# Shorter search steps, raw gate products copied by VectorE, and the sigmoid behind the reload, in an eight-core sparse attention and gMLP layer

## The chip, the cores and the metric

The kernel runs on all eight cores of one Trainium2 chip, one launch, without communication between the cores. Core c works for batch row c // 4 of the prompt and for sample c. The time is the device time of the slowest core in microseconds (us). Each core has TensorE (matrix products, PE in the profile, with PEld its weight loads), VectorE (DVE), ScalarE (ACT), GpSimd (POOL) and SyncE (SP), which run their own instruction streams and meet at semaphores.

## What is computed

One layer with two mixers, for a prompt of 2 x 4096 tokens and eight single sample tokens. Cut to what matters:

```python
h = rmsnorm(x) @ w_in            # split into q, k, v, q_idx, w_idx, k_idx, z_a, u, v_b, z_b, g_a, g_b
# mixer A: sparse attention
score = einsum(relu(q_idx . k_idx), w_idx)       # 16 index heads of 128, causal
idx   = top_k(score, 256)                        # per query
o_a   = softmax(q . k[idx]) @ v[idx]             # 8 heads, 2 kv heads
# mixer B: chunked gMLP
o_b   = gelu(u) * (tril(W_s) layernorm(gelu(v_b)) + b)
# merge
y_a = (o_a * silu(z_a)) @ w_proj_a ;  y_b = (o_b * silu(z_b)) @ w_proj_b
y   = rmsnorm(x + (sigmoid(g_a) * y_a + sigmoid(g_b) * y_b) @ w_out)
```

## The kernel before

Each core owns eight blocks of 128 query tokens, one in each stretch of 512 keys, so that block i attends to 512 (i + 1) keys. It runs these stages in order: the normalised input and k, v, k_idx of all 4096 tokens (to about 220 us), the query projections with the sample's search beside them (to 433), then index blocks and attention blocks with gate units in between (to 1065), the gMLP part, the u and z_b projections, 16 rounds of branch projections with the merge, and the output projection.

**Index and attention blocks.** TensorE runs index block 0, index block 1, two early gate units, attention 0, index block 2, attention 1, index block 3, and so on. Index block i has 8 (i + 1) pairs: `idx_scores` (line 907 on) multiplies index queries by keys into two banks, ScalarE's relu (line 1320) writes them out, and `idx_sum` adds them with the head weights into bank 4, one group of 512 keys per eight pairs. ScalarE copies each finished group into `accs` (`score_copy`, line 1373). The last group of block i is copied behind the first exp of attention i - 1 where `ahead(i - 1)` holds (attention 3 to 6), since there TensorE computes two tiles of attention scores ahead of the last `idx_sum`; before these it waits for `mask_dve` of i - 1. In the other cases it waits for the mask ahead of the attention block.

**The search.** VectorE finds for every query the 256th largest score by halving an interval 16 times. `setup(i)` takes the largest and smallest score over all keys (lines 1785 to 1799), adds the causal penalty, and calls `bracket`. `iterate(i, k)` counts the scores at or above the middle `TC[k]` (line 1805, one pass over all 512 (i + 1) keys, then the read of the accumulator) and derives the next middle in two dependent operations of one column (lines 1808 and 1810). `mask(i)` subtracts the last half interval (line 1816) and writes 0 or -1 for every key (line 1820); TensorE adds the mask, times 30000, to the attention scores. After mask(i) VectorE does setup(i + 1) and, between the normalisations of attention i (lines 1827 and 1832) and the copies of its transposed output (line 1838), a few steps of search i + 1 (`before_norm`); the others follow, up to 16.

**Gate units.** A unit is the projection of 128 columns (for g_a, f = 0 to 15, or z_a, f = 16 to 23) for the core's 1024 tokens and the sample: 48 matmuls, in three thirds of 352, 352 and 321 columns in three banks. Index block i gets `units[i]` of them, `units = [0, 1, 2, 1, 2, 2, 3, 3]`, and `steps_at` spreads the matmuls evenly over the pairs from the third to the last but one. Units 1 and 2 are run whole ahead of attention 0, and units 16 to 23 ahead of attention 7. ScalarE writes each third out as tanh(x / 2) into one staging buffer, `stgf` (`third_out`, line 1349), behind a wait for the spill of the same third of the unit before; SyncE spills it to DRAM (line 512). A third's bank is used again one unit later, behind `fill_act`.

**The merge.** In each of 16 rounds SyncE reloads one g_a unit from DRAM (line 536), VectorE adds 1 and multiplies by y_a (line 1954), ScalarE computes sigmoid(g_b) from the bank (line 1448), VectorE multiplies that by y_b (line 1962) and adds the two with the factor 1/2 (lines 1965 and 1968).

All queues run in the order in which they are written, by hand; every wait is a semaphore against a constant.

## Time and profile before

| | us |
|---|---|
| median of 3 runs | 1593.94 (lowest 1593.45) |
| the profiled execution | 1592.17 |
| its span on the slowest core, 6 | 1591.1 (the cores: 1579.9 to 1591.1) |
| busy in the span | TensorE 1494.7, VectorE 869.6, ScalarE 752.0, GpSimd 158.3 |

The profile is one execution; a line number is a line of the kernel before. TensorE's matmuls are pipelined, and their ends are modelled, so its busy share is no measure of how near it is to its peak.

### The profile page before, as it was taken

What the parts mean: (1) busy time and instruction counts of PE and PEld (TensorE: products, weight loads), DVE (VectorE), ACT (ScalarE), POOL (GpSimd) and SP (SyncE); (2) the same over time, 40 slices, a digit from 0 to 9 for tenths busy, and PEclk for the clock granted to TensorE, in tenths of its full rate; (3) what the DMA queues carried; (4) which work ended last, traced back from release to release, by engine and by line L of the source; (5) the groups of instructions that cost most, each with busy time, mean ns of one, the idle gap of its engine ahead of it and who ended that gap; (6) DMA issues with size and microseconds to landing.
All of it is one profiled execution on the core that took longest, in us unless ns stands there. A gap on an engine that the chain in (4) does not pass through costs nothing.

```text
span 1591.1 us, 30187 instructions; the slowest of 8 cores (1579.9 to 1591.1 us)
## 1 busy us (share of the span) xinstructions
PE 1494.7 (94%) x10866; PEld 857.0 (54%) x10866; DVE 869.6 (55%) x1543; ACT 752.0 (47%) x1234; POOL 158.3 (10%) x315
## 2 busy tenths in 40 slices
PE   4999989999997979999999999999999999999997
PEld 2666656666643434435344356664666666666443
DVE  3887730015775788889878889626310222332334
ACT  3766622210166779799899993474221100000212
POOL 1232231100010000000000000101000111110000
PEclk9999999999999989999999999999999999999999
DMA  8898736743243211111120213931344888884542
GB/s 187 270 270 249 216 69 95 117 75 59 38 73 62 45 27 27 28 31 25 32 50 6 54 23 64 166 105 27 66 72 76 128 150 154 151 146 82 185 152 113
DMA packets 46369, 157.73 MB, mean 99 GB/s; under 512 B 6393, under 2 KB 13068, under 8 KB 39951
## 3 DMA queue, kind: packets, MB, share of 16 engines
q0 software_dynamic: 28032, 89.68, 32.9%
q1 hardware_dynamic: 18194, 66.13, 13.4%
q8 instruction: 92, 1.51, 0.4%
q14 instruction: 51, 0.42, 0.1%
HBM read 197.17 MB, written 29.38 MB: 142 GB/s over the span
## 4 chain that ended last, share of the span: by engine, by line
PE 80%; DVE 8%; DMA 4%; issue 3%; ACT 3%; POOL 0%; DVEq 0%; ACTq 0%; SPq 0%; POOLq 0%
PE psall L876 36%; PE psall L744 7%; PE psall L916 6%; DVE arena L1805 5%; PE psall L1204 5%; PE psall L1064 4%; PE psall L967 4%; PE psall L1047 4%; PE psall L1048 4%; PE psall L1122 3%; PE psall L932 2%; PE psall L716 2%; PE psall L745 2%; DMA arena<-wkvki 2%; ACT arena L1320 1%
## 5 line engine op out<-in xcount | busy, mean ns | idle before, releaser
L876 PE MATMUL psall<-arena 128*128 128x352 bf16 x3984 | 607.8, 309 | 4.7 <-DVE arena L1578 1.7
L876 PEld LDWEIGHTS psall<-arena 128*128 128x128 bf16 x3984 | 380.4, 98 | 188.2 <-issue 5.8
L1805 DVE TENSOR_SCALAR_CACHE_REDUCE arena<-arena 128x512 uint8<-128x512 f32 (+7 forms) x128 | 334.3, 2611 | 14.6 <-DVE arena L1810 0.5
L1320 ACT ACTIVATE arena<-psall 128x1024 bf16<-128x1024 f32 x288 | 282.3, 1033 | 23.6 <-PE psall L916 20.3
L916 PE MATMUL psall<-arena 128*128 128x512 bf16 x576 | 172.9, 384 | 17.5 <-ACT arena L1320 14.2
L1338 ACT ACTIVATE arena<-psall 128x512 bf16<-128x512 f32 x288 | 170.4, 597 | 39.3 <-PE psall L1048 22.5
L744 PE MATMUL psall<-arena 128*128 128x512 bf16 x512 | 145.3, 384 | 10.6 <-ACT arena L1258 7.2
L967 PE MATMUL psall<-arena 128*128 128x352 bf16 (+1 forms) x672 | 140.9, 312 | 0.0
L1064 PEld LDWEIGHTS psall<-arena 128*128 128x128 bf16 x1152 | 87.8, 98 | 74.9 <-issue 13.4
L1047 PE MATMUL psall<-arena 128*128 128x512 bf16 x288 | 113.4, 394 | 11.9 <-ACT arena L1349 7.1
L1064 PE MATMUL psall<-arena 128*128 128x129 bf16 x1152 | 113.3, 221 | 2.6 <-ACT arena L1338 1.6
L745 PE MATMUL psall<-arena 128*128 128x128 bf16 x512 | 113.0, 221 | 0.0
L1048 PE MATMUL psall<-arena 128*128 128x512 bf16 x288 | 112.2, 389 | 0.0
L1204 PE MATMUL psall<-arena 128*128 128x512 bf16 x512 | 110.9, 379 | 0.0
L1448 ACT ACTIVATE arena<-psall 128x352 f32<-128x352 f32 (+1 forms) x48 | 18.4, 456 | 193.1 <-PE psall L876 193.0
L1962 DVE TENSOR_TENSOR arena<-psall,arena 128x352 f32<-128x352 f32 (+1 forms) x48 | 21.7, 507 | 147.6 <-PE psall L876 147.6
L967 PEld LDWEIGHTS psall<-arena 128*128 128x128 bf16 x672 | 55.6, 98 | 66.0 <-issue 29.9
L744 PEld LDWEIGHTS psall<-arena 128*128 128x128 bf16 x512 | 50.5, 99 | 73.8 <-issue 18.6
L916 PEld LDWEIGHTS psall<-arena 128*128 128x128 bf16 x576 | 46.3, 97 | 74.0 <-issue 57.6
L1204 PEld LDWEIGHTS psall<-arena 128*128 128x128 bf16 x512 | 50.0, 98 | 60.5 <-issue 0.8
L1491 DVE SCALAR_TENSOR_TENSOR arena<-arena 128x2048 bf16<-128x2048 f32 (+1 forms) x33 | 77.6, 2351 | 5.5 <-DVE arena L1487 5.2
L639 POOL DMA_DIRECT2D arena<-wfm x24 | 13.1, 546 | 560.8 <-PE psall L967 435.4
(290 smaller groups left out, 1425.3 us busy)
## 6 DMA issues: line engine op xcount, KB each, us to landing
arena<-x_all SPq DMA_DIRECT2D x40, 1024.0 KB, 8.2
arena<-wfm POOLq DMA_DIRECT2D x80, 512.0 KB, 6.4
arena<-spill_g SPq DMA_DIRECT2D x16, 512.5 KB, 8.9
arena<-wout POOLq DMA_DIRECT2D x16, 512.0 KB, 9.1
y_own<-arena POOLq DMA_DIRECT2D x8, 1024.0 KB, 4.2
spill_g<-arena SPq DMA_DIRECT2D x32, 176.0 KB, 3.8
knew<-arena POOLq DMA_DIRECT2D x32, 128.0 KB, 6.1
vnew<-arena POOLq DMA_DIRECT2D x32, 128.0 KB, 6.7
```

The costliest lines, as they stand in the source:

```text
L744: pe.matmul(ps[bKV][:, 0:512], lhsT=htb3[:, c, :], rhs=Wk3[:, c, 0:512], start=(c == 0), stop=(c == 15))
L745: ins = pe.matmul(ps[bKI][:, 0:128], lhsT=htb3[:, c, :], rhs=Wk3[:, c, 512:640], start=(c == 0), stop=(c == 15))
L876: ins = pe.matmul(ps[banks[t]][:, 0:SPL[t + 1] - SPL[t]], lhsT=w_c, rhs=src_c[:, SPL[t]:SPL[t + 1]], start=first, stop=last)
L916: ins = pe.matmul(ps[pa + u][:, 0:512], lhsT=qiT[:, t8 * 128:(t8 + 1) * 128], rhs=kiT_all[:, cols], start=True, stop=True)
L967: ins = pe.matmul(ps[unit_banks(f)[t]][:, 0:SPL[t + 1] - SPL[t]], lhsT=w3[:, c, :], rhs=hT3[:, c, SPL[t]:SPL[t + 1]], start=(c == 0), stop ...
L1047: pe.matmul(ps[bk][:, 0:512], lhsT=kT3[:, g, kb * 128:(kb + 1) * 128], rhs=qT3[:, 4 * g:4 * g + 4, tok], start=True, stop=False)
L1048: pe.matmul(ps[bk][:, 0:512], lhsT=negm[:, kb * 128:(kb + 1) * 128], rhs=identB4, start=False, stop=True).then_inc(att_pe.sem, att_pe.up(( ...
L1064: ins = pe.matmul(acc, lhsT=pt[:, u * 128:(u + 1) * 128], rhs=v4[:, kb, g, 0:129], start=(kb == 0 and u % 2 == 0), stop=(kb == nkb - 1), s ...
L1204: ins = pe.matmul(ps[banks[gi]][0:nparts, 0:512], lhsT=lhs_fn(c), rhs=v3(wo[gi][c // 4], 4)[:, c % 4, :], start=(c == 0), stop=(c == 15))
L1320: act.activation(out=Rb[n % 4], in_=psall[:, pa * 512:(pa + 2) * 512], func=AF.Relu).then_inc(idx_act.sem, idx_act.up(n))
L1338: act.activation(out=PT[n % 3], in_=ps[sbank(i, n - anum[(i, 0, 0)])][:, 0:512], func=AF.Exp, scale=SCALE).then_inc(att_act.sem, att_act.u ...
L1805: v = done(dve.tensor_scalar(out=jnk3[:, 0:span], in0=accs[i % 2][:, 0:span], scalar1=TC[:, k:k + 1], scalar2=None, op0=ALU.is_ge, op1=ALU ...
```

## The change

It has five parts:

- **Search step.** `iterate` first makes both candidates for the next middle (`nxt`, from a table of plus and minus half intervals), then counts with the start value 0.5 - 256, so that the result is at least 0.5 or at most -0.5, and picks the candidate by min and max in one operation. For that the scores are held times 2^-40 (`UNIT`).
- **Bracket and setup.** The bracket takes three dependent operations fewer. For i > 0 one reduction over the earlier keys gives 256 maxima, and their least and greatest replace the second long reduction. The last group goes from bank 4 to `accs` in one operation of VectorE, with the penalty; ScalarE's copy of it is gone, and TensorE waits for `score_dve` in its place.
- **Gate units.** Units 0 to 15 are spilled as raw products. Units 0 to 2 are still copied by ScalarE; the 13 units 3 to 15 are copied by VectorE (`raw_out`), in `search_and_fill`, between the steps of search i, for the thirds of index block i + 1. `iterate_to` there stops at 15 steps until the last third is out.
- **Staging.** Unit 2 has a staging buffer of its own, `stge`, and its copies don't wait for the spill of unit 1.
- **Merge.** ScalarE applies the sigmoid to the reloaded g_a unit, ahead of that of g_b, and VectorE waits for it; its two operations lose their constants.

The lines that change, without their context:

```diff
+UNIT = 2.0 ** -40
...
+    stge = buf(128.5, 4 * (TOK + 1), F32)
-    HK = bs[:, 0:NIT + 1]
-    TC = bs[:, 32:32 + NIT + 2]
+    STEP = bs[:, 0:2 * NIT].rearrange("p (k s) -> p k s", s=2)
+    TC = bs[:, 32:32 + NIT + 1]
+    nxt = bs[:, 52:54]
-    tmpc = bs[:, 65:66]
-    rmin2 = bs[:, 68:69]
-    lo0 = bs[:, 69:70]
...
+    def unit_stage(f):
+        return stge if f == early_unit + 1 else stgf
...
+    def by_dve(f):
+        return first_unit[2] <= f < tail_unit
+    def filled(f, t):
+        return fill_dve if by_dve(f) else fill_act
...
-                sp.wait_ge(fill_act.sem, fill_act.at((f, t)))
-                sp.dma_start(out=spill_g[f][:, SPL[t]:SPL[t + 1]], in_=stgf[:, SPL[t]:SPL[t + 1]]).then_inc(out_sp[t].sem, out_sp[t].up(f))
+                sp.wait_ge(filled(f, t).sem, filled(f, t).at((f, t)))
+                sp.dma_start(out=spill_g[f][:, SPL[t]:SPL[t + 1]], in_=unit_stage(f)[:, SPL[t]:SPL[t + 1]]).then_inc(out_sp[t].sem, out_sp[t].up(f))
...
-                pe.wait_ge(score_act.sem, score_act.at(gn - 1))
+                if kg == 0:
+                    pe.wait_ge(score_dve.sem, score_dve.at(i - 1))
+                else:
+                    pe.wait_ge(score_act.sem, score_act.at(gn - 1))
...
-                    pe.wait_ge(fill_act.sem, fill_act.at((f - 1, t)))
+                    pe.wait_ge(filled(f - 1, t).sem, filled(f - 1, t).at((f - 1, t)))
...
+            if kb == 0 and g == 1 and i + 1 < OWN:
+                pe.wait_ge(score_dve.sem, score_dve.at(i + 1))
-                pe.wait_ge(fill_act.sem, fill_act.at((f - 1, 2)))
+                pe.wait_ge(filled(f - 1, 2).sem, filled(f - 1, 2).at((f - 1, 2)))
...
-                if t[1:] == (0, 0) and ahead(i):
-                    score_copy(i + 1, i + 1)
-            if f >= 1:
+            if f >= 1 and f != early_unit + 1:
-            act.activation(out=stgf[:, SPL[t]:SPL[t + 1]], in_=ps[unit_banks(f)[t]][:, 0:SPL[t + 1] - SPL[t]], func=AF.Tanh, scale=0.5).then_inc(
+            act.copy(out=unit_stage(f)[:, SPL[t]:SPL[t + 1]], in_=ps[unit_banks(f)[t]][:, 0:SPL[t + 1] - SPL[t]]).then_inc(
...
-            act.copy(out=accs[i % 2][:, kg * 512:(kg + 1) * 512], in_=ps[4][:, 0:512]).then_inc(score_act.sem, score_act.up(gn))
+            act.activation(out=accs[i % 2][:, kg * 512:(kg + 1) * 512], in_=ps[4][:, 0:512], func=AF.Copy, scale=UNIT).then_inc(
+                score_act.sem, score_act.up(gn))
...
-                    for f, t in thirds_done(i, 8 * kg + j - 2):
+                    if i == 1:
+                        for f, t in thirds_done(i, 8 * kg + j - 2):
+                            third_out(f, t)
+            if i == 1:
+                for m in (8 * i + 6, 8 * i + 7):
+                    for f, t in thirds_done(i, m):
-            for m in (8 * i + 6, 8 * i + 7):
-                for f, t in thirds_done(i, m):
-                    third_out(f, t)
-            if not (i >= 1 and ahead(i - 1)):
-                score_copy(i, i)
...
+            act.wait_ge(in_ga[cb % 2].sem, in_ga[cb % 2].at(cb))
+            act.activation(out=gA[cb % 2], in_=gA[cb % 2], func=AF.Sigmoid).then_inc(ga_act.sem, ga_act.up(cb))
...
-            v = done(dve.tensor_scalar(out=w0, in0=w0, scalar1=float(2.0 ** -10), scalar2=1e-3, op0=ALU.mult, op1=ALU.add))
-            dve.wait_ge(self_dve.sem, v)
-            v = done(dve.tensor_tensor(out=lo0, in0=rmin, in1=w0, op=ALU.subtract))
-            dve.wait_ge(self_dve.sem, v)
-            v = done(dve.tensor_tensor(out=w0, in0=rmax, in1=lo0, op=ALU.subtract))
-            dve.wait_ge(self_dve.sem, v)
-            v = done(dve.tensor_scalar(out=HK, in0=pow2[:, 0:NIT + 1], scalar1=w0, scalar2=None, op0=ALU.mult))
-            dve.wait_ge(self_dve.sem, v)
-            v = done(dve.tensor_tensor(out=TC[:, 0:1], in0=lo0, in1=HK[:, 0:1], op=ALU.add))
+            v = done(dve.tensor_scalar(out=w0, in0=w0, scalar1=float(1.0 + 2.0 ** -10), scalar2=1e-3 * UNIT, op0=ALU.mult, op1=ALU.add))
+            dve.wait_ge(self_dve.sem, v)
+            done(dve.tensor_scalar(out=bs[:, 0:2 * NIT], in0=halving.rearrange("p k s -> p (k s)"), scalar1=w0, scalar2=None, op0=ALU.mult))
+            v = done(dve.scalar_tensor_tensor(out=TC[:, 0:1], in0=w0, scalar=-0.5, in1=rmax, op0=ALU.mult, op1=ALU.add))
...
-                dve.tensor_reduce(out=rmax2, in_=ac[:, 0:i * 512], axis=AX.X, op=ALU.max)
-                v = done(dve.tensor_reduce(out=rmin2, in_=ac[:, 0:i * 512], axis=AX.X, op=ALU.min))
+                v = done(dve.tensor_reduce(out=smax, in_=v3(ac[:, 0:i * 512], 256), axis=AX.X, op=ALU.max))
-            dve.wait_ge(score_act.sem, score_act.at(gnum[(i, i)]))
-            v = done(dve.tensor_tensor(out=ac[:, last], in0=ac[:, last], in1=pn, op=ALU.add))
-            dve.wait_ge(self_dve.sem, v)
-            v = done(dve.tensor_reduce(out=rmin, in_=ac[:, last], axis=AX.X, op=ALU.min))
-            dve.wait_ge(self_dve.sem, v)
-            v = done(dve.scalar_tensor_tensor(out=ac[:, last], in0=pn, scalar=-2.0, in1=ac[:, last], op0=ALU.mult, op1=ALU.add))
-            dve.wait_ge(self_dve.sem, v)
+                dve.tensor_reduce(out=rmin, in_=smax, axis=AX.X, op=ALU.min)
+                dve.tensor_reduce(out=rmax2, in_=smax, axis=AX.X, op=ALU.max)
+            dve.wait_ge(idx_pe.sem, idx_pe.at(("acc", 8 * gnum[(i, i)] + 7)))
+            ins = dve.scalar_tensor_tensor(out=ac[:, last], in0=ps[4][:, 0:512], scalar=UNIT, in1=pn, op0=ALU.mult,
+                                           op1=ALU.subtract if i > 0 else ALU.add)
+            ins.then_inc(score_dve.sem, score_dve.up(i))
+            dve.wait_ge(score_dve.sem, score_dve.at(i))
+            if i == 0:
+                v = done(dve.tensor_reduce(out=rmin, in_=ac[:, last], axis=AX.X, op=ALU.min))
+                dve.wait_ge(self_dve.sem, v)
+                v = done(dve.scalar_tensor_tensor(out=ac[:, last], in0=pn, scalar=-2.0, in1=ac[:, last], op0=ALU.mult, op1=ALU.add))
+                dve.wait_ge(self_dve.sem, v)
-                dve.tensor_tensor(out=rmin, in0=rmin, in1=rmin2, op=ALU.min)
-            v = done(dve.tensor_scalar(out=jnk3[:, 0:span], in0=accs[i % 2][:, 0:span], scalar1=TC[:, k:k + 1], scalar2=None,
+            done(dve.tensor_scalar(out=nxt, in0=STEP[:, k, :], scalar1=TC[:, k:k + 1], scalar2=None, op0=ALU.add))
+            v = done(dve.tensor_scalar(out=jnk3[:, 0:span], in0=accs[i % 2][:, 0:span], scalar1=TC[:, k:k + 1], scalar2=0.5 - TOPK,
-            v = done(dve.scalar_tensor_tensor(out=tmpc, in0=cnt, scalar=TOPK - 0.5, in1=HK[:, k:k + 1], op0=ALU.is_ge, op1=ALU.mult))
-            dve.wait_ge(self_dve.sem, v)
-            v = done(dve.scalar_tensor_tensor(out=TC[:, k + 1:k + 2], in0=tmpc, scalar=HK[:, k + 1:k + 2], in1=TC[:, k:k + 1],
-                                              op0=ALU.subtract, op1=ALU.add))
+            v = done(dve.tensor_scalar(out=TC[:, k + 1:k + 2], in0=cnt, scalar1=nxt[:, 0:1], scalar2=nxt[:, 1:2], op0=ALU.min, op1=ALU.max))
-            v = done(dve.tensor_tensor(out=thr[:, i:i + 1], in0=TC[:, NIT:NIT + 1], in1=HK[:, NIT:NIT + 1], op=ALU.subtract))
+            v = done(dve.tensor_tensor(out=thr[:, i:i + 1], in0=TC[:, NIT:NIT + 1], in1=STEP[:, NIT - 1, 1:2], op=ALU.add))
...
+        def raw_out(f, t):
+            dve.wait_ge(proj_pe.sem, proj_pe.at(NF + f if t == 2 else (f, t)))
+            dve.wait_ge(out_sp[t].sem, out_sp[t].at(f - 1))
+            dve.tensor_copy(out=stgf[:, SPL[t]:SPL[t + 1]], in_=ps[unit_banks(f)[t]][:, 0:SPL[t + 1] - SPL[t]]).then_inc(
+                fill_dve.sem, fill_dve.up((f, t)))
+        def search_and_fill(i):
+            k0, todo = k_of[i], [(f, t) for f in range(first_unit[i + 1], first_unit[i + 1] + units[i + 1]) for t in range(3)]
+            for q, (f, t) in enumerate(todo):
+                iterate_to(i, min(NIT - 1, k0 + 1 + (q + 1) * (NIT - k0) // len(todo)))
+                raw_out(f, t)
+            iterate_to(i, NIT)
+            if 1 <= i < OWN - 1:
+                search_and_fill(i)
...
-            dve.wait_ge(in_ga[cb % 2].sem, in_ga[cb % 2].at(cb))
+            dve.wait_ge(ga_act.sem, ga_act.at(cb))
-                ins = dve.scalar_tensor_tensor(out=ga[:, part], in0=ga[:, part], scalar=1.0, in1=ps[b3[t]][:, 0:SPL[t + 1] - SPL[t]],
-                                               op0=ALU.add, op1=ALU.mult)
+                ins = dve.tensor_tensor(out=ga[:, part], in0=ps[b3[t]][:, 0:SPL[t + 1] - SPL[t]], in1=ga[:, part], op=ALU.mult)
...
-            dve.scalar_tensor_tensor(out=mixTs[:, cb:cb + 1], in0=ga[:, TOK:TOK + 1], scalar=0.5, in1=gB[:, TOK:TOK + 1], op0=ALU.mult, op1=ALU.add)
+            dve.tensor_tensor(out=mixTs[:, cb:cb + 1], in0=ga[:, TOK:TOK + 1], in1=gB[:, TOK:TOK + 1], op=ALU.add)
-                ins = dve.scalar_tensor_tensor(out=mixT3[:, cb, part], in0=ga[:, part], scalar=0.5, in1=gB[:, part], op0=ALU.mult, op1=ALU.add)
+                ins = dve.tensor_tensor(out=mixT3[:, cb, part], in0=ga[:, part], in1=gB[:, part], op=ALU.add)
```

Left out are the declarations of three semaphores, of the 256 maxima `smax` and of the table `halving`, which GpSimd fills at the start with 31 memsets of one column more than the 17 of before (line 565).

## Rows read from the trace of the kernel before

**Rows 1.** The page's part 4, the chain that ended last: by engine, by line.

```profile
PE 80%; DVE 8%; DMA 4%; issue 3%; ACT 3%; POOL 0%; DVEq 0%; ACTq 0%; SPq 0%; POOLq 0%
...
PE psall L876 36%; PE psall L744 7%; PE psall L916 6%; DVE arena L1805 5%; PE psall L1204 5%; PE psall L1064 4%; PE psall L967 4%; PE psall L1047 4%; PE psall L1048 4%; PE psall L1122 3%; PE psall L932 2%; PE psall L716 2%; PE psall L745 2%; DMA arena<-wkvki 2%; ACT arena L1320 1%
```

**Rows 2.** Instructions in time (start, us, engine, line): TensorE behind masks 1 to 3.

```profile
530.66 0.19 PE L1014 MATMUL psall<-arena 128*128 128x4 bf16 x2 [2.47 <-DVE arena L1820]
...
586.57 0.19 PE L1026 MATMUL psall<-arena 128*128 128x4 bf16 x2 [8.37 <-DVE arena L1820]
...
652.49 0.58 PE L1047 MATMUL psall<-arena 128*128 128x512 bf16 x1 [3.28 <-DVE arena L1820]
```

**Rows 3.** The same view: masks 4 and 6, first matmuls of attention 4 and 6.

```profile
726.21 1.55 DVE L1820 TENSOR_SCALAR arena<-arena 128x2560 bf16<-128x2560 f32 x1 [0.18 <-DVE arena L1816]
...
911.73 2.09 DVE L1820 TENSOR_SCALAR arena<-arena 128x3584 bf16<-128x3584 f32 x1 [0.18 <-DVE arena L1816]
...
728.81 0.38 PE L1047 MATMUL psall<-arena 128*128 128x512 bf16 x1
...
924.16 0.38 PE L1047 MATMUL psall<-arena 128*128 128x512 bf16 x1
```

**Rows 4.** The same view, ScalarE at the end of index block 7.

```profile
919.08 0.49 ACT L1349 ACTIVATE arena<-psall 128x352 f32<-128x352 f32 x1
...
919.42 5.03 ACT L1320 ACTIVATE arena<-psall 128x1024 bf16<-128x1024 f32 x5
...
924.48 0.44 ACT L1349 ACTIVATE arena<-psall 128x321 f32<-128x321 f32 x1
```

**Rows 5.** The same view, TensorE and ScalarE ahead of attention 0.

```profile
487.82 0.58 PE L1047 MATMUL psall<-arena 128*128 128x512 bf16 x1 [7.08 <-ACT arena L1349]
...
483.71 0.46 ACT L1349 ACTIVATE arena<-psall 128x352 f32<-128x352 f32 x1 [10.26 <-DMA spill_g<-arena]
```

**Rows 6.** Windows (stretch: us, TensorE busy, clock, DMA): two core 6, last core 1.

```profile
652.00:660.00 8.00, 7.51 (x39) 0.60 0.57 61
...
761.00:768.00 7.00, 6.21 (x26) 0.52 0.01 4
...
755.00:768.00 13.00, 12.79 (x85) 1.00 0.05 16
```

**Rows 7.** Instructions in time, VectorE: one search step at 3072 keys.

```profile
752.14 3.41 DVE L1805 TENSOR_SCALAR_CACHE_REDUCE arena<-arena 128x3072 uint8<-128x3072 f32 x1
...
755.66 0.16 DVE L1808 SCALAR_TENSOR_TENSOR arena<-arena 128x1 f32<-128x1 f32 x1
...
755.94 0.22 DVE L1810 SCALAR_TENSOR_TENSOR arena<-arena 128x1 f32<-128x1 f32 x1
...
756.28 3.41 DVE L1805 TENSOR_SCALAR_CACHE_REDUCE arena<-arena 128x3072 uint8<-128x3072 f32 x1
```

**Rows 8.** The same view: a small operation without wait, then a count.

```profile
541.68 0.21 DVE L1864 TENSOR_SCALAR arena<-arena 1x8 bf16<-1x8 f32 x1
...
541.81 1.79 DVE L1805 TENSOR_SCALAR_CACHE_REDUCE arena<-arena 128x1536 uint8<-128x1536 f32 x1
```

**Rows 9.** Groups of instructions by line (busy us, mean ns | idle before).

```profile
L1785 DVE TENSOR_REDUCE arena<-arena 128x1 f32<-128x512 f32 (+6 forms) x7 | 16.0, 2281 | 8.3 <-ACT arena L1373 8.3
...
L1564 DVE COPY arena<-psall 128x512 f32<-128x512 f32 x32 | 21.8, 681 | 0.0
...
L1962 DVE TENSOR_TENSOR arena<-psall,arena 128x352 f32<-128x352 f32 (+1 forms) x48 | 21.7, 507 | 147.6 <-PE psall L876 147.6
...
L1448 ACT ACTIVATE arena<-psall 128x352 f32<-128x352 f32 (+1 forms) x48 | 18.4, 456 | 193.1 <-PE psall L876 193.0
```

**Rows 10.** Instructions in time, TensorE in index block 6: core 6, core 1.

```profile
761.78 0.62 PE L932 MATMUL psall<-arena 128*32 128x512 bf16 x4 [1.74 <-DVE arena L1832]
...
755.02 0.40 PE L932 MATMUL psall<-arena 128*32 128x512 bf16 x4 [1.78 <-DVE arena L1832]
```

**Rows 11.** The chain in time order, at the start: GpSimd's memsets.

```profile
2.37 0.57 POOL arena L565 x17
```

More of the change, by code:

```diff
@@ L139, in emit @@
     pen = small(o, 4096, F32); o += 4096
-    pow2 = small(o, 128, F32); o += 128
+    pow2 = small(o, 64, F32); o += 64
+    halving = small(o, 8 * NIT, F32).rearrange("p (k s) -> p k s", s=2); o += 8 * NIT
     qrel = small(o, 8, F32); o += 32
@@ L308, in emit @@
     gB = buf(176.625, 4 * (TOK + 1), F32)
+    smax = jnk3.bitcast(F32)[:, 0:256]
     junkv = buf(178.5, 2 * KB)
@@ L362, in emit @@
     score_act = sig("score_act")
+    score_dve = sig("score_dve")
     self_dve = sig("self_dve")
@@ L372, in emit @@
     fill_act = sig("fill_act")
+    fill_dve = sig("fill_dve")
+    ga_act = sig("ga_act")
     out_sp = [sig("out_sp%d" % i, 16) for i in range(3)]
@@ L563, in pool_program @@
         pool.iota(iota_i, pattern=[[1, 16]], base=0, channel_multiplier=0).then_inc(const_pool.sem, const_pool.up("iota"))
-        for k in range(NIT + 1):
+        for k in range(16):
             pool.memset(pow2[:, k:k + 1], float(2.0 ** -(k + 1)))
+        for k in range(NIT):
+            pool.memset(halving[:, k, 0:1], float(2.0 ** -(k + 2)))
+            pool.memset(halving[:, k, 1:2], -float(2.0 ** -(k + 2)))
         pool.memset(epsc[:, 0:1], 1e-6)
@@ L1512, in key_penalty @@
                 ins = dve.tensor_scalar(out=pen[:, par * 512:(par + 1) * 512], in0=kposb[:, par * 512:(par + 1) * 512], scalar1=qrel[:, par:par + 1],
-                                        scalar2=CBIG, op0=ALU.is_gt, op1=ALU.mult)
+                                        scalar2=CBIG * UNIT, op0=ALU.is_gt, op1=ALU.mult)
             ins.then_inc(const_dve.sem, const_dve.up("pen"))
```

## The prediction

> **What bounds the kernel now.** I read the page's chain of work that ended last first: TensorE has 80% of it and VectorE 8% [rows 1], and VectorE's share is the search steps on line 1805. So two engines matter, and the place where VectorE enters the chain is where the change acts. The chain in order of time puts it between 500 and 660 us, in the stage of index blocks and attention blocks.
>
> I then looked at how each attention block starts, in the instructions in order of time. TensorE runs index block i+1 with its gate units, then waits for mask(i), then runs attention i. For i = 1, 2, 3 it waits 2.47, 8.37 and 3.28 us for line 1820, the mask [rows 2]. For i = 4, 5, 6 it waits for nothing: the masks of i = 4 and i = 6 start at 726.21 and 911.73 us, run 1.55 and 2.09 us and so end 1.0 and 10.3 us ahead of attention 4 and 6, which start at 728.81 and 924.16 us [rows 3]. In those blocks ScalarE sets the pace: five relus of line 1320 run back to back in 5.03 us, with the tanh of a gate third wedged in at 0.34 us of its time [rows 4]. So a faster search helps i = 1 to 3 only, and a relieved ScalarE helps i = 4 to 6 only.
>
> The last third of a block is the point to see. ScalarE starts its tanh at 924.48 us, 0.32 us after attention 6 has begun [rows 3, 4]. That third's matmuls are the last thing TensorE does ahead of the mask wait, in every index block: `steps_at` ends at the last but one pair. Today nobody near waits for that copy.
>
> Ahead of all this, TensorE stands 7.08 us before attention 0, because ScalarE waited 10.26 us for the spill of the previous gate unit before it could reuse the one staging buffer [rows 5].
>
> **The change, part by part.**
>
> *Second staging buffer for unit 2.* The copy of the second early unit no longer waits for the spill of the first. TensorE still waits for three copies after its last matmul, 3 x 0.35 + 0.4 of latency = 1.45 us. Gain 7.08 - 1.45 = 5.6 us, bounds 4 and 7.1. The long wait also leaves a half clock behind it, as another wait did [rows 6], so I add 1.0 (0 to 2.5): -6.6 us. The other cores wait less than this one at this place, so this term may be worth less for the time of the slowest.
>
> *Search step.* Now: count, read of the accumulator, two dependent small operations. The step takes 4.14 us from count to count at 3072 keys (752.14 to 756.28); the two small operations start 0.28 apart [rows 7]; a count grows by (3.41 - 1.79)/3 = 0.54 us per 512 keys [rows 7, 8]. After: the two candidates are made ahead of the count, and one small operation follows it. What goes is 0.28; what comes is a small operation with a pointer scalar and no wait, after which a count starts 0.13 later [rows 8]. Saving 0.15 us a step, bounds 0 and 0.28. The Trainium skill's "VectorE: DVE Perf Modes", section "Rules for kernel authors", says to minimise the count of operations, since semaphores cost nothing extra; by that rule the step keeps its four instructions and saves 0, and the sum below would be some 6 us higher, the third rival.
>
> *Bracket and setup.* One of two long reductions goes (mean 2.28 us [rows 9]), a penalty add, a 512-wide reduction and three small operations too; two 256-wide reductions come. Setup gets 2.5 to 5 us shorter. For i = 2 to 7 it lies beside attention i-1, where VectorE afterwards waits for the end of a head group, so I take 0 from the path (up to 1 us each where VectorE is late, i = 1 to 3). One credit: in index block 6 TensorE waits 1.74 us for a normalisation that VectorE reached late, and then runs at a granted clock of 0.52 for 7 us [rows 10, 6]. With a setup 4 us shorter VectorE is in time: -1.7 and -3.0 (of 7 x 0.48 = 3.4), -4.7, bounds 0 and -5.1.
>
> *39 copies move from ScalarE to VectorE.* ScalarE loses 0.34 us each [rows 4]. In blocks 4 and 5 five of six thirds lie ahead of the end, 1.7 us; in blocks 6 and 7 eight of nine, 2.7 us. VectorE gains 39 copies of 352 columns out of PSUM. No such copy is in the trace; a 512-column copy takes 0.68 and a 352-column multiply 0.51 [rows 9], and starts overlap the end of the one before, so I take 0.45 (0.40 to 0.68).
>
> *The order on VectorE.* `search_and_fill` does at most 15 of 16 steps ahead of the last third, waits for that third, copies it, and only then does the last step, the threshold and the mask. VectorE runs in order, so mask(i) now waits for the last matmul of the index block, and TensorE's attention i waits for mask(i). In blocks with slack this is a new wait. From the old start of attention: 0.17 to the third's end (0.32 less the latency), 0.15 latency, 0.45 copy, one step (4.14 - 0.15 = 3.99 at 3072, 3.46 at 2560, 4.53 at 3584), 0.3 threshold, mask (1.55, 1.82, 2.09; the middle one interpolated), 0.25 until TensorE starts. Sums: 6.3 us for i = 4, 7.1 for i = 5, 7.9 for i = 6.
>
> After a wait TensorE starts slowly: behind the 3.28 us wait the granted clock averages 0.60 over 8 us [rows 6], 3.2 us of TensorE's time, of which exps on ScalarE cover some. I take 2.5 for each of the three new waits, bounds 0 and 3.2; core 1 waited 1.78 at the same place as core 6 waited 1.74, and kept clock 1.00 [rows 10, 6], which carries the lower bound.
>
> *Sigmoid behind the reload.* 16 activations of 1025 columns, an estimate of 1.1 us each from three of 352 at 0.456. ScalarE idles 193 us ahead of line 1448 [rows 9]. It runs before the gB sigmoid in order; cover gone would cost at most 1.1 us x 16. Taken as 0. The multiply and add on VectorE keep their shapes. The moved score copy of each diagonal block (0.6 us on ScalarE) I take as 0: the accumulator is read on VectorE right after the mask, long before the second head group needs the bank.
>
> *31 more memsets.* GpSimd fills the new table ahead of issuing the first weights, which is on the chain at the start: 17 such memsets take 0.57 us [rows 11], so 31 take 1.0. Bounds 0 and 1.0.
>
> **The sum, by attention block** (us):
> - start to attention 0: 1.0 - 6.6 = -5.6
> - i = 1: the wait is .15+.45+1.83+.3+.74+.25 = 3.7, less 0.3 since the third ends before TensorE is ready, against 2.47: +1.0
> - i = 2: VectorE is the bound throughout; 14 steps save 2.1, three copies cost 1.35: -0.7
> - i = 3: .17+.15+.45+2.91+.3+1.28+.25 = 5.5 against 3.28, less ScalarE's 1.7: +0.5
> - i = 4: 6.3 - 1.7 = +4.6
> - i = 5: 2.5 (clock in attention 4) - 2.7 - 4.7 + 7.1 = +2.2
> - i = 6: 2.5 - 2.7 + 7.9 = +7.7
> - attention 6 slow start: +2.5. Attention 7 starts behind TensorE's and ScalarE's eight z units, and VectorE's shorter setup and steps keep mask(7) in time.
>
> Total +12.2 us. The profiled execution took 1592.17 us (span 1591.1), so 1604.4; the median of the runs is 1593.94, 1.8 above it, which would make 1606. I give 1605.
>
> **Rivals.**
> 1. *TensorE keeps its clock behind the new waits* (as core 1 did): 3 x 2.5 less, 1597. Against it: these waits are 6 to 8 us long, and the 3.28 us one lost the clock. 0.15.
> 2. *The new waits don't come, only the relief does*: -5.6, -8.8 of ScalarE and -4.7: 1573. It would need the last third well ahead of the block's end; the trace has it behind attention's start. It ends faster than before. 0.04.
> 3. *The step saves nothing* (the rule on operation count): about 0.15 x 12 in i = 1, 2.1 in i = 2, 1.8 in i = 3, and 0.15 in each of the last steps, about 6 in all: 1611. For it: four instructions before and after. Against it: the 0.13 of [rows 8]. 0.13.
> 4. *VectorE becomes the bound of every index block*, on the other side: slower. In index block 7 it has 11 steps of 4.53 and nine copies, about 54 us, in a block of some 64 where it starts 5 late: 5 us free. If the count with its new immediate, or the copies, cost over 0.5 us more a step, every further 0.1 costs about 7 us over the six blocks; from 0.8 it passes 2%. 0.03.
>
> The forecast itself: 0.65, with 1599 to 1611 as its own range. All but rival 2 and 4 and the tails lie in 1594 to 1613. 2% (32 us) is about what a measurement of this kernel can tell from no change. Faster by over 2%, under 1562, needs more than rival 2 gives: 0.01. Slower, over 1626, is rival 4: 0.03. Within: 0.96.
>
> **What would show it.** In the changed profile: TensorE's wait on the mask before attention 4, 5, 6 of 6 to 8 us where there was none, ended by line 1820's successor; VectorE idle ahead of its last PSUM copy in each block, ended by line 967's successor; granted clock near 0.5 at the start of attention 4 to 6; the 7.08 us wait down to about 1.5; a step at 3072 keys of about 4.0 us; the 1.74 us wait in index block 6 gone. The prediction is wrong if masks 4 to 6 still come ahead of TensorE, or if VectorE never waits for a third in the late blocks.

## The result, and the profile after

The changed kernel takes 1.0104 times the time of the kernel before (95% interval 1.0075 to 1.0134): some 16 us more, within 2%. The profiled execution took 1608.36 us, span 1607.3 us; forecast were 1605 us and a range of 1594 to 1613. Some executions run with one die at a lower clock, whatever the kernel, and all ratios here leave these out: two of the changed kernel's four (1697.77 and 1818.8 us) are of this kind, so the ratio rests on 1608.36 and 1610.42 us and not on the plain median, 1654.1.

TensorE still carries the chain, with 85% of it where it was 80% in [rows 1]; VectorE's share fell from 8% to 7%. What is new stands in TensorE's waits. Part 4 of the page (core 1, the slowest), the chain that ended last, by engine and by line:

```profile
PE 85%; DVE 7%; issue 3%; ACT 2%; DMA 1%; POOL 0%; DVEq 0%; ACTq 0%; POOLq 0%
PE psall L893 36%; PE psall L761 7%; PE psall L933 6%; PE psall L1226 6%; PE psall L987 5%; PE psall L1067 4%; PE psall L1086 4%; PE psall L1068 4%; DVE arena L1827 4%; PE psall L1144 3%; PE psall L952 2%; PE psall L762 2%; PE psall L733 2%; DMA arena<-wkvki 1%; ACT arena L1342 1%
```

TensorE's waits for VectorE on core 6 (what waited, for which line: us in total, times, longest):

```profile
PE psall L1067 <- DVE arena L1839: 28.1, 4, 7.8
PE psall L1046 <- DVE arena L1839: 8.8, 1, 8.8
PE psall L1034 <- DVE arena L1839: 3.6, 1, 3.6
```

Line 1839 is the mask (line 1820 before), line 1067 the first score matmul of an attention block. Before, TensorE waited there once, 3.28 us for i = 3 [rows 2]; now four times. The instructions in order of time on core 6, attention 0, 3, 4, 5 and 6:

```profile
484.56 0.81 PE L1067 MATMUL psall<-arena 128*128 128x512 bf16 x2 [1.38 <-ACT arena L1369]
...
654.03 0.59 PE L1067 MATMUL psall<-arena 128*128 128x512 bf16 x1 [6.98 <-DVE arena L1839]
...
734.33 0.59 PE L1067 MATMUL psall<-arena 128*128 128x512 bf16 x1 [6.23 <-DVE arena L1839]
...
830.04 0.58 PE L1067 MATMUL psall<-arena 128*128 128x512 bf16 x1 [7.02 <-DVE arena L1839]
...
939.52 0.59 PE L1067 MATMUL psall<-arena 128*128 128x512 bf16 x1 [7.83 <-DVE arena L1839]
```

And VectorE at the end of index block 6, in order of time (core 6):

```profile
823.19 0.49 DVE L1871 COPY arena<-psall 128x321 f32<-128x321 f32 x1 [4.00 <-PE psall L987]
823.60 0.22 DVE L1826 TENSOR_SCALAR arena<-arena 128x2 f32<-128x2 f32 x1
823.73 3.41 DVE L1827 TENSOR_SCALAR_CACHE_REDUCE arena<-arena 128x3072 uint8<-128x3072 f32 x1
827.06 0.08 DVE L1827 DVE_READ_ACCUMULATOR arena<-arena 128x1 f32 x1
827.25 0.27 DVE L1830 TENSOR_SCALAR arena<-arena 128x1 f32<-128x1 f32 x1
827.63 0.16 DVE L1835 TENSOR_TENSOR arena<-arena 128x1 f32<-128x1 f32 x1
827.97 1.82 DVE L1839 TENSOR_SCALAR arena<-arena 128x3072 bf16<-128x3072 f32 x1 [0.18 <-DVE arena L1835]
```

VectorE was idle for 4.00 us, waiting for the gate unit's last third. It then copies it, does the one step it had kept back, and writes the mask; TensorE starts at 830.04, right behind. So it is the order, not VectorE's load, that makes this wait.

From each start of attention to the next on core 6 (starts before: 487.8, 531.1, 587.3, 652.5, 728.8, 821.8, 924.2, 1020.8; after: 484.6, 528.1, 585.3, 654.0, 734.3, 830.0, 939.5, 1037.2), in us:

| stretch | change measured | forecast |
|---|---|---|
| start to attention 0 | -3.2 | -5.6 |
| i = 1 | +0.2 | +1.0 |
| i = 2 | +1.0 | -0.7 |
| i = 3 | +3.5 | +0.5 |
| i = 4 | +4.0 | +4.6 |
| i = 5 | +2.7 | +2.2 |
| i = 6 | +7.1 | +7.7 |
| attention 6 to 7 | +1.1 | +2.5 |
| sum | +16.4 | +12.2 |

From the start of attention 7 to the end of its span, core 6 took 570.3 us before and 569.9 after.

### The profile page after: what moved, and what is told of

The parts are those of the page before. It is cut to its first block, busy times and chain, and to the rows that moved or that the text cites. A ratio compares the mean times of both kernels' runs of the same rounds, so it can differ in the third digit from the quotient of the medians.

```text
span 1607.3 us, 30042 instructions; the slowest of 8 cores (1602.5 to 1607.3 us)
## 1 busy us (share of the span) xinstructions
PE 1495.1 (93%) x10866; PEld 858.4 (53%) x10866; DVE 864.5 (54%) x1552; ACT 751.4 (47%) x1203; POOL 157.8 (10%) x346
## 4 chain that ended last, share of the span: by engine, by line
PE 85%; DVE 7%; issue 3%; ACT 2%; DMA 1%; POOL 0%; DVEq 0%; ACTq 0%; POOLq 0%
PE psall L893 36%; PE psall L761 7%; PE psall L933 6%; PE psall L1226 6%; PE psall L987 5%; PE psall L1067 4%; PE psall L1086 4%; PE psall L1068 4%; DVE arena L1827 4%; PE psall L1144 3%; PE psall L952 2%; PE psall L762 2%; PE psall L733 2%; DMA arena<-wkvki 1%; ACT arena L1342 1%
```

## Experiments

Spans are of the slowest core in the profiled execution: 1591.1 before, 1607.3 after.

### The last copy behind the mask

```diff
-            for q, (f, t) in enumerate(todo):
+            for q, (f, t) in enumerate(todo[:-1]):
                 iterate_to(i, min(NIT - 1, k0 + 1 + (q + 1) * (NIT - k0) // len(todo)))
                 raw_out(f, t)
             iterate_to(i, NIT)
+            return todo[-1]
...
             mask(i)
+            if 1 <= i < OWN - 1:
+                raw_out(*last_third)
```

> The changed kernel, with one line of order changed: in each index block 3 to 7 and 2 VectorE does all its search steps and the mask, and copies the last third behind the mask. Theory (mask waits for the last third): TensorE's four waits ahead of attention 3 to 6, 28.0 us together in the changed kernel, fall to under 5 us, the granted clock at the start of attention 4 to 6 is 1.00, and the span falls from 1607 by 18 to 25 us, to some 1585 us. Rival (VectorE is simply the bound in these blocks, with its copies and steps): the waits stay above 18 us and the span falls by less than 8 us.

Measured: span 1589.6, ratio to the kernel before 0.998 (0.9947 to 1.0012). 17.7 us of span are gone, just under the 18 to 25 expected, and with them all that the change had lost. The waits, same view, core 6:

```profile
PE psall L1067 <- DVE arena L1839: 13.3, 4, 6.3
...
PE psall L1046 <- DVE arena L1839: 8.3, 1, 8.3
PE psall L1034 <- DVE arena L1839: 3.0, 1, 3.0
```

The four waits fall from 28.1 to 13.3 in sum (6.30, 2.63, 2.53 and 1.84 us), between the theory's 5 and the rival's 18. The full clock that was expected behind them came only once: over the 8 us behind the last three the granted clock averaged 0.79, 0.79 and 1.00. The waits remain because VectorE now waits for the last but one third with a step still to come, here ahead of mask 5 (order of time):

```profile
813.46 0.53 DVE L1871 COPY arena<-psall 128x352 f32<-128x352 f32 x1 [2.27 <-PE psall L987]
813.90 0.22 DVE L1826 TENSOR_SCALAR arena<-arena 128x2 f32<-128x2 f32 x1
814.02 3.41 DVE L1827 TENSOR_SCALAR_CACHE_REDUCE arena<-arena 128x3072 uint8<-128x3072 f32 x1
```

### The 39 copies back on ScalarE

```diff
     def by_dve(f):
-        return first_unit[2] <= f < tail_unit
+        return False
```

`idx_block` calls `third_out` in every block again, and `search_and_fill` is not called. Staging buffer, steps, bracket and raw products stay.

> The changed kernel with the 39 copies of units 3 to 15 back on ScalarE, where they stood before; they still copy the raw product, and search step, bracket, staging buffer and the sigmoid behind the reload stay. Theory: masks 4 to 6 come ahead of TensorE again, the wait ahead of attention 3 falls from 7.0 to about 1.5 us and that ahead of attention 2 from 8.8 to about 6 us, and the 1.74 us wait in index block 6 does not return; the span is 25 to 30 us under the changed kernel's 1607, about 1580 us, and 8 to 13 us under the kernel before. Rival (the loss is in the merge, the search step or the start, not in the copies): the span stays above 1600 us.

Measured: span 1573.5 (executions of 1574.79 and 1576.68 us, too few for an interval). Against 1607.3 the copies and their place on VectorE cost 33.8 us, more than the 25 to 30 expected. TensorE waits for the mask twice (core 6):

```profile
PE psall L1046 <- DVE arena L1837: 7.3, 1, 7.3
...
PE psall L1067 <- DVE arena L1837: 1.5, 1, 1.5
```

### The second staging buffer alone

```diff
+    stge = buf(128.5, 4 * (TOK + 1), F32)
...
+    def unit_stage(f):
+        return stge if f == early_unit + 1 else stgf
...
-            if f >= 1:
+            if f >= 1 and f != early_unit + 1:
                 act.wait_ge(out_sp[t].sem, out_sp[t].at(f - 1))
```

in the kernel before, with `unit_stage(f)` for `stgf` in the copy and the spill.

> The kernel before, with the second staging buffer for unit 2 alone. Theory: TensorE's wait ahead of attention 0, 1.9 to 7.1 us on the eight cores, becomes about 1.4 us on all; the cores that were slowest gain 5 to 6 us, those that were fastest 1 to 2, and the slowest core's span falls from 1591 to some 1586 us. Rival (the wait only moves, as the next unit's weights or spills are late in its place): the wait ahead of attention 0 shrinks but attention 1 starts less than 2 us earlier.

Measured: span 1585.1, ratio 0.9955 (0.9938 to 0.9971), 6.0 us off the span. On core 6 attention 0 starts 4.9 earlier, behind a wait of 1.4 for 7.08, and attention 1 starts 6.0 earlier (525.13 for 531.13): the stretch behind the shorter wait is itself 1.1 us shorter, about the 1.0 that the prediction gave to the slow start. The wait is 1.4 on all eight cores, as expected, and so is the span. The cores with the shortest waits before, 3 and 1, did not gain the expected 1 to 2: their attention 0 came 2.0 and 1.6 us later, since in this execution the stage ahead of it ended later on them.

### The old search step, copies on ScalarE

```diff
-            done(dve.tensor_scalar(out=nxt, in0=STEP[:, k, :], scalar1=TC[:, k:k + 1], scalar2=None, op0=ALU.add))
-            v = done(dve.tensor_scalar(out=jnk3[:, 0:span], in0=accs[i % 2][:, 0:span], scalar1=TC[:, k:k + 1], scalar2=0.5 - TOPK,
+            v = done(dve.tensor_scalar(out=jnk3[:, 0:span], in0=accs[i % 2][:, 0:span], scalar1=TC[:, k:k + 1], scalar2=None,
                                        op0=ALU.is_ge, op1=ALU.add, accum_out=cnt))
             dve.wait_ge(self_dve.sem, v)
-            v = done(dve.tensor_scalar(out=TC[:, k + 1:k + 2], in0=cnt, scalar1=nxt[:, 0:1], scalar2=nxt[:, 1:2], op0=ALU.min, op1=ALU.max))
+            v = done(dve.scalar_tensor_tensor(out=tmpc, in0=cnt, scalar=TOPK - 0.5, in1=STEP[:, k - 1, 0:1] if k else half0, op0=ALU.is_ge, op1=ALU.mult))
+            dve.wait_ge(self_dve.sem, v)
+            v = done(dve.scalar_tensor_tensor(out=TC[:, k + 1:k + 2], in0=tmpc, scalar=STEP[:, k, 0:1], in1=TC[:, k:k + 1], op0=ALU.subtract, op1=ALU.add))
```

One small operation a block is added for `half0`.

> The version with the 39 copies on ScalarE, but each search step again as before: the count, then two small dependent operations. Staging buffer, bracket, the last score block's way and the memsets stay as changed. Theory (a new step saves 0.10 us, read at 1536 keys, and VectorE ends last only behind masks 2 and 3): 16 steps of 0.10 in each of blocks 2 and 3, some 3 us more than 1573.5, so 1576 to 1577, with the waits behind masks 2 and 3 longer by 1.6 each. Rival A (no step saves anything that ends on the path, the 11.6 us between the staging buffer alone and this version are the bracket's and ScalarE's score copies'): 1573.5. Rival B (the step carries most of the 11.6): 1580 or more.

Measured: span 1581.4, ratio 0.9929 (0.991 to 0.9948). That is 7.9 us above the same version with the new step, where about 3 were expected: rival B. One step at 1536 keys in order of time, the new one first:

```profile
560.69 0.23 DVE L1824 TENSOR_SCALAR arena<-arena 128x2 f32<-128x2 f32 x1
560.82 1.81 DVE L1825 TENSOR_SCALAR_CACHE_REDUCE arena<-arena 128x1536 uint8<-128x1536 f32 x1
562.55 0.08 DVE L1825 DVE_READ_ACCUMULATOR arena<-arena 128x1 f32 x1
562.75 0.27 DVE L1828 TENSOR_SCALAR arena<-arena 128x1 f32<-128x1 f32 x1
563.12 0.23 DVE L1824 TENSOR_SCALAR arena<-arena 128x2 f32<-128x2 f32 x1
563.26 1.80 DVE L1825 TENSOR_SCALAR_CACHE_REDUCE arena<-arena 128x1536 uint8<-128x1536 f32 x1
```

```profile
560.71 1.81 DVE L1827 TENSOR_SCALAR_CACHE_REDUCE arena<-arena 128x1536 uint8<-128x1536 f32 x1
562.45 0.08 DVE L1827 DVE_READ_ACCUMULATOR arena<-arena 128x1 f32 x1
562.63 0.16 DVE L1830 SCALAR_TENSOR_TENSOR arena<-arena 128x1 f32<-128x1 f32 x1
562.91 0.22 DVE L1832 SCALAR_TENSOR_TENSOR arena<-arena 128x1 f32<-128x1 f32 x1
563.25 1.81 DVE L1827 TENSOR_SCALAR_CACHE_REDUCE arena<-arena 128x1536 uint8<-128x1536 f32 x1
```

From count to count 2.44 against 2.54: 0.10 us a step, 1.6 in a block of 16 steps. On core 6 the stretches of i = 1 to 4 are 2.3, 2.4, 2.7 and 1.6 us longer with the old step, so the path pays more than the steps themselves in the first three; where the rest comes from (TensorE's slower start behind the longer waits, `half0`) these runs don't separate. For i = 4 it shows in the clock: behind the wait for mask 3, 2.81 us for 1.54, the granted clock averages 0.79 over 8 us where it was 1.00.

The run settles a second point. In the kernel with the staging buffer alone, TensorE's wait in index block 6 is still there, with the low clock behind it (core 6, first in order of time, then as a window: stretch, its length, busy us of TensorE, its weight loads, VectorE, ScalarE and GpSimd, then the granted clock, DMA share and GB/s):

```profile
755.86 0.62 PE L936 MATMUL psall<-arena 128*32 128x512 bf16 x4 [1.91 <-DVE arena L1836]
```

```profile
755.00:762.00 7.00, 6.14 (x26) 2.46 (x27) 4.96 (x7) 2.18 (x3) 0.00 (x0) 0.52 0.01 2
```

With the old step, but the new bracket and setup, TensorE runs the same stretch at full clock, and no wait for VectorE stands in it:

```profile
755.00:762.00 7.00, 7.00 (x48) 3.10 (x47) 6.66 (x5) 6.60 (x9) 0.00 (x0) 1.00 0.00 1
```

The stretch of i = 5 is 5.1 us shorter (93.3 and 88.3) with the same step in both. What differs between these two kernels near this place is the bracket, the setup, the way of the last score group and the raw copy in place of the tanh. 1.9 us of it are the wait. About 2.7 are the clock: on cores 3, 4 and 7 of the first kernel the stretch took 90.6 to 90.7 us behind a wait of the same length. The kernel before shows the same in one execution: behind waits of 1.70 to 1.78 us the stretch took 93.0 us on cores 0, 4, 6 and 7 and 90.3 on cores 1, 2, 3 and 5. So such a wait need not cost the clock.

### The memsets, and what they do to GpSimd

Between the end of GpSimd's memsets and its first weight issue the changed kernel has a gap that nothing in it explains (order of time, core 6):

```profile
3.96 0.09 POOL L585 MEMSET arena<- 128x1 f32 x1
7.93 0.70 POOL L587 DMA_DIRECT2D arena<-wkvki  x1 [3.88 <-issue]
```

Before, the first issue was at 2.99. First the 32 memsets of the halving table were moved behind the eight issues, in the changed kernel:

> The changed kernel with GpSimd's 32 memsets of the new table moved behind its eight issues of the first weights. Theory: the first issue starts at about 3.0 us as before (7.9 in the changed kernel), the stage of keys and values ends some 4 us earlier, and so does the kernel: span about 1603 us. Rival (the transfers of the first weights are bound by something else, the inputs' own transfers): the first issue is earlier but the first matmuls after it are not, and the span stays within 1 us.

Measured: first issue at 2.95 again; span 1605.1, ratio 1.0103 (1.007 to 1.0136). The first matmul behind the key and value stage comes at 227.45 on core 6 and 227.90 on core 1 (230.78 and 231.73 with the change). 2.2 us of span came back, half of what was expected. The ratio alone does not show it, 1.0103 for 1.0104; the cores do: attention 0 starts at 481.5 us in the mean of the eight, for 483.3.

Then more memsets were added to the kernel before, at its line 565:

```diff
-        for k in range(NIT + 1):
+        for k in range(NIT + 1 + 31):
             pool.memset(pow2[:, k:k + 1], float(2.0 ** -(k + 1)))
```

> The kernel before with 31 more memsets of one column each in GpSimd's start, nothing else. Theory (the 3 to 4 us that GpSimd stands without work before its first issue come with the number of instructions ahead of it): the first weight issue at 7 to 8 us on core 6, where it stood at 2.99, and the key and value stage of some cores 1 to 4 us later; span 1592 to 1594. Rival (the gap belongs to something else in the changed kernel): the first issue at 4.0, the 1.0 us of the memsets alone.

> The kernel before with 15 more memsets in GpSimd's start, nothing else. If the gap before the first issue grows with the count of instructions ahead: first issue near 5.3 us on core 6. If there is one stop at a fixed place in the instruction stream: either near 3.5, without a gap, or near 7.4 with the same gap of 3 to 4 us as with 31.

Measured, core 6: with 31 more the gap is there (order of time), and the DMA view of the first 12 us has one packet of an instruction queue (packets, MB, share):

```profile
3.96 0.09 POOL L568 MEMSET arena<- 128x1 f32 x1
7.84 0.70 POOL L570 DMA_DIRECT2D arena<-wkvki  x1 [3.79 <-issue]
```

```profile
q14 instruction: 1, 0.01, 0.5%
```

With 15 more there is neither gap nor packet:

```profile
3.44 0.09 POOL L568 MEMSET arena<- 128x1 f32 x1
3.48 4.48 POOL L570 DMA_DIRECT2D arena<-wkvki  x8
```

So the gap doesn't grow in step with the count: none with 15 more, 3.8 us with 31. That points to one stop at a place in the instruction stream, and the packet says that instructions were fetched in that time; no run moves the place itself. The Trainium skill's "Runtime: NRT & Kernel Launch", section "Instruction fetch mechanics", has engines refilled in blocks of instructions and calls the cost of crossing a boundary mostly hidden. A fetch at this place agrees with the page; here 3.8 us of it were not hidden, and the measurement decides.

The spans, 1590.8 and 1591.7 in one execution each, are not apart from 1591.1, although with 31 more the stage behind starts 5.3 late on core 6 (232.31 for 227.04), attention 0 is 4.1 late (its wait is 5.6 for 7.08) and attention 4 still 3.5. Not all of this is the gap: with 15 more, whose first issue is 0.5 late, core 6 is 2.1 late at the first place (229.16) and 2.6 at attention 0. In the mean of the eight cores the stage behind starts at 227.0 before, 227.5 with 15 more and 230.3 with 31.

Attention 5 is only 0.8 late with 31 more. The stretch between has the same 1.74 us wait in index block 6, now at 765.30, and around it this; from 765 to 772 the clock is 1.00 too:

```profile
765.30 0.40 PE L932 MATMUL psall<-arena 128*32 128x512 bf16 x4 [1.74 <-DVE arena L1832]
```

```profile
762.00:770.00 8.00, 5.89 (x39) 2.40 (x40) 6.35 (x11) 6.12 (x7) 0.00 (x0) 1.00 0.01 3
```

The same wait at the same place on the same core, in kernels that differ in memsets alone, once with a granted clock of 0.52 behind it [rows 6], once with 1.00. The memsets need not be the reason, as the cores of the kernel before differ in this among themselves. On core 6 most of what was lost at the start came back here as clock that was not lost, and this delay's own price can't be read from these two spans. The changed kernel has no such wait, and there the memsets cost about 2 us.

### Two combinations

The copies on ScalarE and the memsets behind the issue:

> The changed kernel with its 39 copies on ScalarE and the 32 memsets of the halving table behind GpSimd's issue of the first weights. Theory (VectorE's copies and the late first issue are the change's two costs, and they add): the span of the version with the copies on ScalarE, 1573.5, less the 2 us that the later memsets gave with the copies on VectorE, so 1571 to 1572, with the first issue back at 2.95 us. Rival (the 2 us came through the waits behind the masks, which this version lacks): 1573.5.

Measured: 1572.48 us median, span 1571.6, ratio 0.9865 (0.9847 to 0.9882). The 2 us add: 1.9 of span, and attention 0 starts at 481.5 us in the mean of the eight cores, for 483.9 with the memsets ahead of the issue. This version is faster than both kernels, though by less than 2% against the kernel before.

The last copy behind the mask, all 16 steps ahead of the last but one copy, and the memsets behind the issue. Against the first experiment:

```diff
-                iterate_to(i, min(NIT - 1, k0 + 1 + (q + 1) * (NIT - k0) // len(todo)))
+                iterate_to(i, min(NIT, k0 + 1 + (q + 1) * (NIT - k0) // (len(todo) - 1)))
```

> The changed kernel with the last third's copy of each block behind that block's mask, the search steps spread over the copies ahead of it alone, and the 32 memsets of the halving table behind the issue of the first weights. Theory (VectorE's 39 copies cost the path what they take beside the steps, wherever they stand, and only the wait for the last third can be taken away): the span of the version with the last copy moved, 1589.6, less 2 for the memsets, 1587 to 1588; the waits behind the masks stay near 13 us over four, since the copies that remain ahead still take their 0.59 each. Rival (with another spread of the steps VectorE keeps pace, the waits come to under 6 us): 1580 or less, near the version with the copies on ScalarE.

Measured: 1583.23 us median, ratio 0.9942 (0.9925 to 0.9959); the slowest core spans 1587.7, core 6 1577.3 (1589.1 in the first experiment). On core 6 the waits for masks 5 and 6 are gone, those for 3 (6.3) and 4 (2.6) remain:

```profile
PE psall L1067 <- DVE arena L1839: 8.9, 2, 6.3
```

Half of each theory: the wait of the late blocks was one of order, and a different order removes it; in blocks 1 to 4 the copies cost VectorE time that it doesn't have. Against the version with the copies on ScalarE the stretches of i = 1 to 4 are 3.0, 3.8, 3.2 and 3.1 us longer, that of i = 5 is the same, and that of i = 6 is 1.5 shorter. By the spans of core 6 the copies on VectorE, placed like this, are still 10.3 us dearer than on ScalarE (1577.3 and 1567.0).

## Why the prediction was right, and where not

**The result.** 1605 was forecast, 1608 measured, same within 2%, and the mechanism that was to carry it, a mask that waits for the last third, is what the trace and two of the experiments show. The sum hides misses of both signs: the start and the stretches of i = 2 and 3 came 7.1 us dearer than forecast, the other five together 2.9 cheaper. That the total is so near is partly luck.

**The order on VectorE: right.** Forecast waits of 6.3, 7.1 and 7.9 us for i = 4, 5, 6; measured 6.23, 7.02 and 7.83. Rival 2 (the waits don't come) falls with them. Its 1573 is no confirmed number, though the version with the copies on ScalarE has a span of 1573.5. Rival 2 counted 8.8 us of relief for ScalarE, which that version does not have, and nothing for the faster search in the early blocks. Against the kernel before, its core 6 gains 3.5 us ahead of attention 0, 3.3, 2.4, 1.5 and 2.9 in the stretches of i = 1 to 4, 4.7 in that of i = 5 and 0.9 in that of i = 6: another sum with nearly the same total. Rival 4 (VectorE becomes the bound of every index block) fails in the late blocks, where VectorE stands idle for 4.00 us ahead of the last copy; in the early ones it holds, as the last combination shows.

**ScalarE's relief and the slow start: right in sum, each too large where it can be told apart.** In stretches 4 to 6 all but the wait was forecast at -1.7, -4.9 and -0.2 us; measured -2.2, -4.3 and -0.7 (stretch less wait, so for i = 4 it is 80.3 - 6.2 - 76.3). For i = 6 the last combination divides it: there no wait for a mask and no low clock stand in the stretch (granted clock 1.00 from 812 to 820 us), and it takes 100.0 us. So the changed kernel, whose stretch less its wait takes 101.7, lost some 1.7 us to the slow start (2.5 forecast). Against the 102.3 of before, relief and what else changed are worth 2.3 (2.7 forecast); only 1.5 of it are the copies gone from ScalarE, by the 101.5 of the version that keeps them there. The granted clock behind the waits of 6 to 8 us was low (windows, core 6):

```profile
734.00:742.00 8.00, 7.61 (x51) 3.75 (x53) 7.26 (x13) 4.94 (x9) 0.00 (x0) 0.77 0.12 24
...
830.00:838.00 8.00, 7.75 (x55) 3.92 (x56) 7.26 (x12) 5.29 (x9) 0.00 (x0) 0.80 0.00 1
...
939.00:947.00 8.00, 7.42 (x51) 3.70 (x53) 7.26 (x13) 4.94 (x9) 0.00 (x0) 0.79 0.00 0
```

Averages of 0.77 to 0.80 over 8 us, not the 0.60 of [rows 6]: the clock is lost, against rival 1, but 1.6 to 1.8 us of it (8 x 0.2 to 0.23) rather than 3.2. Behind mask 3, where the wait is 6.98 us, it is 0.68. The slow start behind attention 6 was the term too large, +1.1 for +2.5.

**Index block 6: right.** The 1.74 us wait is gone, and the clock behind it restored. Forecast was -4.7 from a shorter setup; measured are 5.1 us less between two kernels that differ in bracket, setup, score path and the kind of copy. Which of these did it is not shown.

**The step: right in sign, mis-sized.** 0.15 us was forecast, 0.10 measured. The last operation of the step, with two pointer scalars, takes 0.27, not the 0.22 of the one it replaces, and the operation made ahead of the count delays it by 0.13. Rival 3 (a step saves nothing, since its four instructions stay four) is refuted all the same: with as many instructions in a step the old one costs 7.9 us of span. Its price of 6 us was also not that of the prediction's own sum: there masks 1 and 3 wait for the last third, with one step left behind it, so that a step that saves nothing would have cost some 3 us (2.1 + 5 x 0.15). The Trainium skill's rule in "VectorE: DVE Perf Modes", section "Rules for kernel authors", would have made these two versions equal; the measurement decides against that use of it.

**The copies: mis-sized, and the larger miss.** 0.45 us each was forecast. A group of the page after (busy, mean ns | idle before):

```profile
L1871 DVE COPY arena<-psall 128x352 f32<-128x352 f32 x26 | 13.6, 524 | 16.8 <-PE psall L987 11.7 <-DVE arena L1830 5.2
```

0.52 us for the copy itself, and 0.24 us ahead of it behind line 1830. In block 2 a step with a copy takes 3.03 us where one without takes 2.44, so a copy costs 0.59. There three copies cost 1.8 where 14 steps save 1.4: a loss where -0.7 was forecast, though +1.0 is more than the 0.4 of these two. The rest is no more than the cores of the kernel before differ by in this stretch, 54.9 to 56.2 us. In block 3 VectorE comes to the mask in this order (core 6):

```profile
645.08 0.52 DVE L1871 COPY arena<-psall 128x352 f32<-128x352 f32 x1 [0.24 <-DVE arena L1830]
...
648.62 0.49 DVE L1871 COPY arena<-psall 128x321 f32<-128x321 f32 x1 [0.24 <-DVE arena L1830]
649.03 0.22 DVE L1826 TENSOR_SCALAR arena<-arena 128x2 f32<-128x2 f32 x1
649.15 2.34 DVE L1827 TENSOR_SCALAR_CACHE_REDUCE arena<-arena 128x2048 uint8<-128x2048 f32 x1
```

The third's last matmul ended at 647.05, and VectorE, a step behind, took it 1.6 us later. The forecast had VectorE waiting for the third here, with a wait of 5.5 us; it came to 6.98. The other half of this stretch's miss is that ScalarE's 1.7 us of relief did not show: without the wait the stretch is 61.7 us for 61.9 before. Why is open.

**Start: the wait right, what precedes it missed.** The staging buffer cut the wait to 1.38 (forecast 1.45), and alone brought attention 0 forward by 4.9 us. But the 31 memsets, forecast at 1.0 us, moved the first issue from 2.99 to 7.93. Attention 0 came only 3.2 earlier, so some 1.7 us of that reached it.

**The merge: right.** It was put at nothing, and the 570.3 and 569.9 us from attention 7 to the end bear that out.

**One core.** The sum was made for core 6, the slowest, which had the longest wait ahead of attention 0. The cores' spans went from 1579.9 to 1591.1 before to 1602.5 to 1607.3 after: the median core of die 0 lost 21.9 us (1582.7 to 1604.6), that of die 1 16.9. The prediction saw that the staging term would be worth less on other cores, but did not carry it into the number. Nor did it carry that on core 1, as on 2, 3 and 5, there was no lost clock in index block 6 to win back. Here it mattered little, as core 1 ended only 0.2 us behind core 6.

## What to carry to other kernels

Work that an in-order engine takes over brings its waits along: ask of each moved copy what it waits for and who waits for the next result behind it. Put a result that others need ahead of any wait for late data, and finish its last step before the copy. An engine with idle time on average can still be without it in the blocks that count: here the copies were 10 us cheaper on ScalarE, which looked the busier of the two in the late blocks. By the stretches the loss lies in blocks 1 to 4 and the copies of block 6 are better on VectorE; a split by block was not run.

## What was not expected of the hardware

- GpSimd stood still for 2.9 to 4.2 us (core 2 and core 1 of the changed kernel) ahead of its first DMA issue once 31 more instructions stood ahead of it, with a packet of an instruction queue in that time; 15 more gave no such stop. So small constants belong behind the first issues.
- Whether TensorE loses its clock behind a short wait is not settled by the wait: behind 1.7 to 1.8 us at one place four of the eight cores of the kernel before fell to a granted clock of 0.52 to 0.57 and took 2.7 us longer, and four kept 1.00; core 6, at 0.52 there, kept 1.00 in the kernel with 31 more memsets. In both, two shorter waits of 0.89 and 0.32 us stand just ahead on core 6, so they do not tell the cases apart either. Nor did a longer wait always leave a lower clock: over the 8 us behind it the average was 0.60 after 3.28 us [rows 6], 0.79 after 2.53 and 2.63, 0.68 after 6.98, and 0.77 to 0.80 after 6.23, 7.02 and 7.83.
- Two small operations of one column are not alike: 0.16 us for one with an immediate and a tensor, 0.22 with a pointer scalar, 0.27 with two.
